# Turning three of the four blocks of normed tokens by a round trip through DRAM and VectorE

## The chip, the cores and the metric

The kernel runs on one core of one Trainium2 chip. The core has TensorE (matrix products and transposes, rows PE and PEld in the profile), VectorE (DVE), ScalarE (ACT), GpSimd (POOL, used here only to issue DMAs) and SyncE (SP, the queue that issues most DMAs), an on-chip memory of 128 partitions (SBUF), an accumulator memory of 8 banks (PSUM) and DRAM behind 16 DMA engines. The metric is device time of one execution in microseconds (us); smaller is better.

## The reference, cut to what matters

One decoder layer over 2048 tokens of width 1024, all in fp32. The change touches only the first line below, and how its result reaches the projection `h @ w_cols`.

```python
h = rms_norm(x, norm_mix_g[i])            # x * rsqrt(mean(x*x) + eps) * g, over the 1024 features
z = h @ w_cols                            # 1024 -> 2560 columns
...                                       # token shift, RWKV-7 heads and banded attention on z
x = x + jnp.concatenate([rwkv_out, swa_out], axis=-1) @ w_out[i]
u = rms_norm(x, norm_mlp_g[i])
x = x + jnp.square(jax.nn.relu(u @ w_ff_up[i])) @ w_ff_down[i]
e = rms_norm(p[i] @ ple_proj[i], ple_norm_g[i])
x = x + e * jax.nn.sigmoid(x @ ple_gate[i])
return rms_norm(x, final_norm_g)
```

## The kernel before

**Tiling.** The 2048 tokens are 4 blocks of 512 (`BLOCKS`, `TBK`), each block 4 tiles of 128 tokens (`TPB`). Three generators hold the work of every engine: `norm`/`proj` (a block's normalisation and input projection), `mix` (RWKV and attention of one 128-token tile, 26 steps) and `fin` (everything behind, per block). `whole_program` runs `norm(0)` and `proj(0)` alone; then `proj(1)`, `proj(2)`, `proj(3)` beside the mixes of tiles 0 to 3, in an order given by the table `BESIDE_PROJ`; then each `fin` beside the next block's mixes. Every engine follows the same order, each in its own queue, and semaphores join them.

**The projection.** `proj(b)` has 20 chunks `f`, each 128 output columns over 512 tokens. Precision comes from three products per feature group (high x high, low x high, high x low), so a chunk is 24 matmuls of 512 columns (L588, L591, L592). Its weights land in one of four buffers `wraw_f` (SP, L379, three chunks ahead); ScalarE rounds them to `w_hi` (L966), VectorE takes the rest as `w_lo` (L1289), both for chunk `f + 1` while TensorE works on chunk `f`. TensorE's `begin` waits for `w_lo`. Behind the chunk, ScalarE copies the PSUM bank (L1031), and for the first 14 chunks VectorE makes the token shift (L1333, L1338, L1340, L1342); SP stores the result to `zT` (L439). In the mix, steps stand between chunks; a step that needs VectorE waits for it.

**The next block's normalisation inside `proj(b)`, b = 0 to 2.** At f = 3 to 6 ScalarE sums the squares of tile j = f - 3 and takes the root (L972, L974), VectorE scales the tile (L1293, L1295) into `e`, whose memory is named `stage_f` in the trace. Behind chunks 10, 12, 14 and 16 stands a *round* r = 0 to 3: TensorE transposes 8 squares of 128x128 (`norm_round`, L558) from `e` to two PSUM banks (feature groups k = 2r, 2r + 1); ScalarE takes the high part with the gain (`norm_high`, L980, 2 instructions), VectorE the low part (`norm_low`, L1300, 2 instructions). These are 12 rounds in all. Block 0 is turned in `norm(0)` (L566), outside the rounds. In the text "block 1" is what `proj(0)` normalises, "block 2" what `proj(1)`, "block 3" what `proj(2)` does.

**In-order queues.** On ScalarE, `high` of the next chunk's weights stands right behind `norm_high`; on VectorE `low` of them stands behind `norm_low`, and the mix's next step behind `low`. GpSimd issues only the loads of `p` (L1279), by 32x32 blocks, each turned by VectorE (`V.transpose`, which turns each 32x32 square in place of it; L1641).

Of the kernel before, what the change touches and what calls it, by code (L numbers as in the profile page):

```python
# [13 lines left out]
P = 128  # L14
SEQ, D, PLE, FF = 2048, 1024, 256, 4096
DK = D // P
# [222 lines left out]
def finish_layer(nc, x, p, mixT, out, params, consts, ple_g, final_g, w_out, w_up, w_down, w_ple, w_gate, first_block):  # L239
# [3 lines left out]
    with ExitStack() as ctx:  # L243
# [86 lines left out]
        norm_pe, norm_act, norm_dve = Marks(sem("norm_pe"), NORM_PE), Marks(sem("norm_act"), NORM_ACT), Marks(sem("norm_dve"), NORM_DVE)  # L330
        proj_pe, proj_act, proj_dve = Marks(sem("proj_pe"), PROJ_PE), Marks(sem("proj_act"), PROJ_ACT), Marks(sem("proj_dve"), PROJ_DVE)
# [35 lines left out]
        with nc.Block() as block:  # L367
            @block.sync
            def _(sp):
# [11 lines left out]
                def load_x_tiles(b):  # L381
                    for j in range(TPB) if b else (0, 2):
                        if b:
                            sp.wait_ge(*norm_dve.done(b - 1, f"xn{j}"))
                        sp.dma_start(xr[:, j, :], x[b * TBK + j * P:b * TBK + (j + 1) * P, :]).then_inc(x_tile_in[j], 16)
# [46 lines left out]
                def proj(b):  # L432
                    for f in range(ZT):
                        load_weights(proj_chunk(b, f) + 3)
                        yield
                        if f == 0 and b < BLOCKS - 1:
                            load_x_tiles(b + 1)
                        sp.wait_ge(*(proj_dve.done(b, f"zs{f}") if f < RWT else proj_act.done(b, f"copy{f}")))
# [31 lines left out]
                def fin(b):  # L470
# [7 lines left out]
                    for i in range(8):  # L478
                        chunk()
                        yield  # L480
                        if i == 0:
                            if b:
                                sp.wait_ge(*fin_dve.done(b - 1, "x_add1_3"))
                            else:
                                sp.wait_ge(*norm_dve.done(BLOCKS - 1, "xn3"))
# [52 lines left out]
            def _(pe):  # L538
# [11 lines left out]
                def norm_round(b, r):  # L550
                    if r == 0:
                        for j in range(TPB):
                            pe.wait_ge(*norm_dve.done(b, f"xn{j}"))
                    else:
                        pe.wait_ge(*norm_dve.done(b, f"lo{2 * r - 1}"))
                    for k in (2 * r, 2 * r + 1):
                        for j in range(TPB):
                            mm = T.transpose(ps[:, norm_bank(b, k), j * P:(j + 1) * P], e[:, j, k * P:(k + 1) * P], ident)  # L558
                    mm.then_inc(norm_pe.mark(f"turn{r}"), 1)

# [10 lines left out]
                def proj(b):  # L571
                    hi, lo = hT[b % 2]
                    for f in range(ZT):
# [23 lines left out]
                        if b < BLOCKS - 1 and f in (10, 12, 14, 16):  # L597
                            norm_round(b + 1, f // 2 - 5)
# [355 lines left out]
            def _(act):  # L954
# [13 lines left out]
                def norm_sums(b, j):  # L968
                    act.wait_ge(x_tile_in[j], 16 * (b + 1))
                    if b and j == 0:  # L970
                        act.wait_ge(*norm_pe.done(b - 1, "turn3"))
# [5 lines left out]
                def norm_high(b, r):  # L977
                    act.wait_ge(*norm_pe.done(b, f"turn{r}"))
                    for k in (2 * r, 2 * r + 1):
                        S.activation(hT[b % 2][0][:, k, :], ps[:, norm_bank(b, k), :], ACT.Copy, scale=gain_of[0][:, k:k + 1]).then_inc(  # L980
# [290 lines left out]
            def _(pool):  # L1271
                for b in range(BLOCKS):
# [510 lines left out]
```

## Time and profile before

| | us |
|---|---|
| median of 3 runs (2709.26 to 2710.2) | 2709.49 |
| the profiled execution | 2710.33 |
| its span in the trace | 2708.4 |
| TensorE busy | 2668.9 (99%) |
| VectorE busy | 1764.9 (65%) |
| ScalarE busy | 1098.6 (41%) |
| GpSimd busy | 13.1 (0%) |
| mean granted clock of TensorE | 0.996 of full speed |

The span is one execution, its rows start at 0; the 1.9 us between span and time lie around it. A row of a timeline gives start and length in us, engine, line and operation, and in square brackets how long the engine sat idle before it and on whom it waited. "x8" behind a row means that eight like instructions are merged in it, and its length is that of all. Matmuls overlap in a pipeline, so the pace of TensorE is read from start to start.

### The profile page before, as it was taken

The numbers are of one execution on the slowest core, as the hardware profiler recorded it, in microseconds if no ns is written. First come the engines' busy times: TensorE is split into PE (matmuls) and PEld (weight loads), VectorE is DVE, ScalarE is ACT, GpSimd is POOL, SyncE is SP. The second block draws the span as 40 slices with busy tenths as digits, with TensorE's granted clock in tenths as the row PEclk, the third lists the DMA queues.
The fourth block names the chain that finished last, engine by engine and source line by source line (L and its number), as shares of the span: only waits on it lengthen the run. The fifth ranks groups of instructions, "written<-read, shape, count | busy, mean of one in ns | idle before, by whom it ended". The sixth has DMA issues, their size and how long they took to land.

```text
span 2708.4 us, 57582 instructions
## 1 busy us (share of the span) xinstructions
PE 2668.9 (99%) x25170; PEld 2162.0 (80%) x25170; DVE 1764.9 (65%) x3045; ACT 1098.6 (41%) x1862; POOL 13.1 (0%) x20
## 2 busy tenths in 40 slices
PE   8999999999999999999999999999999999999998
PEld 6877787787878878878788878887878788888886
DVE  5477887857777674776785756867767565444345
ACT  4354444345333433653334325543434254232235
POOL 0000000000000000000000000000000000000000
PEclk9999999999999999999999999999999999999999
DMA  6554544463333333352332433533332345333332
GB/s 193 154 171 140 159 128 129 124 209 96 91 104 115 91 103 117 138 141 83 107 103 84 116 96 134 162 93 103 90 104 78 98 133 156 97 100 94 97 106 78
DMA packets 374854, 319.14 MB, mean 118 GB/s; under 512 B 48939, under 2 KB 326604, under 8 KB 374604
## 3 DMA queue, kind: packets, MB, share of 16 engines
q1 hardware_dynamic: 370160, 310.53, 38.3%
q8 instruction: 198, 3.24, 0.5%
q0 software_dynamic: 768, 2.10, 0.4%
q10 hardware_dynamic: 3676, 2.84, 0.4%
q14 instruction: 52, 0.43, 0.0%
HBM read 277.65 MB, written 38.14 MB: 117 GB/s over the span
## 4 chain that ended last, share of the span: by engine, by line
PE 79%; ACT 1%; DVE 1%; issue 0%; ACTq 0%
PE ps L815 14%; PE ps L818 13%; PE ps L819 13%; PE ps L857 9%; PE ps L860 9%; PE ps L861 8%; PE ps L700 2%; PE ps L672 1%; PE ps L828 1%; PE ps L771 1%; PE ps L611 1%; PE ps L588 1%; PE ps L592 1%; PE ps L591 1%; PE ps L625 1%; PE ps L748 1%
## 5 line engine op out<-in xcount | busy, mean ns | idle before, releaser
L1289 DVE TENSOR_TENSOR w_lo<-wraw_f,w_hi 128x1024 fp32r<-128x1024 f32 x408 | 497.2, 1219 | 339.9 <-ACT w_hi L966 338.5
L966 ACT ACTIVATE w_hi<-wraw_f 128x1024 fp32r<-128x1024 f32 x408 | 430.2, 1054 | 589.9 <-PE ps L815 500.5
L815 PE MATMUL ps<-w_hi,h_hi 128*128 128x512 f32 x1280 | 509.4, 398 | 0.0
L818 PE MATMUL ps<-w_lo,h_hi 128*128 128x512 f32 x1280 | 499.3, 390 | 0.0
L819 PE MATMUL ps<-w_hi,h_lo 128*128 128x512 f32 x1280 | 498.9, 390 | 0.0
L857 PE MATMUL ps<-act_hi,w_hi 128*128 128x512 f32 x1024 | 412.8, 403 | 1.6 <-DVE w_lo L1289 1.4
L860 PE MATMUL ps<-act_lo,w_hi 128*128 128x512 f32 x1024 | 399.9, 390 | 0.0
L861 PE MATMUL ps<-act_hi,w_lo 128*128 128x512 f32 x1024 | 398.9, 390 | 0.0
L1158 ACT ACTIVATE h_hi<-tmp 128x512 fp32r<-128x512 f32 x128 | 80.9, 632 | 511.8 <-DVE tmp L1633 511.8
L815 PEld LDWEIGHTS ps<-w_hi,h_hi 128*128 128x128 f32 x1280 | 240.3, 188 | 55.1 <-issue 5.2
L819 PEld LDWEIGHTS ps<-w_hi,h_lo 128*128 128x128 f32 x1280 | 240.3, 188 | 51.8
L818 PEld LDWEIGHTS ps<-w_lo,h_hi 128*128 128x128 f32 x1280 | 240.5, 188 | 46.7
L857 PEld LDWEIGHTS ps<-act_hi,w_hi 128*128 128x128 f32 x1024 | 192.1, 188 | 48.3 <-issue 4.1
L861 PEld LDWEIGHTS ps<-act_hi,w_lo 128*128 128x128 f32 x1024 | 192.3, 188 | 41.5
L860 PEld LDWEIGHTS ps<-act_lo,w_hi 128*128 128x128 f32 x1024 | 192.4, 188 | 35.8
L1636 DVE TENSOR_TENSOR h_lo<-tmp,h_hi 128x512 fp32r<-128x512 f32 x128 | 88.6, 692 | 156.0 <-ACT tmp L1159 156.0
L1633 DVE SCALAR_TENSOR_TENSOR tmp<-ps,stage_f 128x512 f32<-128x512 f32 x128 | 88.2, 689 | 120.3 <-PE ps L861 117.6
L588 PE MATMUL ps<-act_hi,w_hi 128*128 128x512 f32 x320 | 129.7, 405 | 4.3 <-DVE w_lo L1289 4.0
L588 PE MATMUL ps<-h_hi,w_hi 128*128 128x512 f32 x320 | 129.5, 405 | 0.5 <-DVE h_lo L1300 0.5
L815 PE MATMUL ps<-w_hi,act_hi 128*128 128x512 f32 x320 | 126.3, 395 | 0.1
L591 PE MATMUL ps<-h_lo,w_hi 128*128 128x512 f32 x320 | 125.6, 393 | 0.0
L591 PE MATMUL ps<-act_lo,w_hi 128*128 128x512 f32 x320 | 125.6, 393 | 0.0
(227 smaller groups left out, 3743.2 us busy)
## 6 DMA issues: line engine op xcount, KB each, us to landing
wraw_f<-in_w_ff_up SPq DMA_DIRECT2D x256, 256.0 KB, 3.4
wraw_f<-in_w_ff_down SPq DMA_DIRECT2D x128, 512.0 KB, 3.9
wraw_f<-in_w_in SPq DMA_DIRECT2D x80, 512.0 KB, 4.4
zT<-tmp SPq DMA_DIRECT2D x80, 256.0 KB, 2.1
wraw_f<-in_w_out SPq DMA_DIRECT2D x32, 512.0 KB, 4.3
wraw_f<-in_w_gate SPq DMA_DIRECT2D x32, 512.0 KB, 3.8
zs<-zT SPq DMA_DIRECT2D x16, 896.0 KB, 5.8
h_lo<-mixT SPq DMA_DIRECT2D x4, 2048.0 KB, 9.0
```

The source lines that it names most:

```text
L588: mm = T.matmul(dst, wh, hi[:, k, :], start=(k == 0), stop=False)
L591: T.matmul(dst, wh, lo[:, k, :], start=False, stop=False)
L815: mm = T.matmul(ps[:, j, :], ah, wh, start=(first and k == 0), stop=False)
L818: T.matmul(ps[:, j, :], ah, wl, start=False, stop=False)
L819: mm = T.matmul(ps[:, j, :], al, wh, start=False, stop=(final and k == 1))
L857: mm = T.matmul(ps[:, bank, :], wh, act_hi[:, k, :], start=(k == 0), stop=False)
L860: T.matmul(ps[:, bank, :], wh, act_lo[:, k, :], start=False, stop=False)
L861: mm = T.matmul(ps[:, bank, :], wl, act_hi[:, k, :], start=False, stop=(k == DK - 1))
L966: S.activation(w_hi[:, n % 2, :], raw[:, n % 4, :], ACT.Copy).then_inc(w_hi_done, 1)
L1289: V.tensor_tensor(w_lo[:, n % 2, :], raw[:, n % 4, :], w_hi[:, n % 2, :].bitcast(F32), ALU.subtract).then_inc(w_lo_done, 1)
L1633: V.scalar_tensor_tensor(tmp[:, i % 2, :], ps[:, up_bank(g, i), :], 0.0, inv_row, ALU.max, ALU.mult).then_inc(fin_dve.mark(f"relu{g}_{i}"), 1)
L1636: V.tensor_tensor(h_lo[:, i, :], tmp[:, i % 2, :], h_hi[:, i, :].bitcast(F32), ALU.subtract).then_inc(fin_dve.mark(f"h_lo{g}_{i}"), 1)
```

## The change

`norm_round` is gone: TensorE makes no transposes for blocks 1 to 3 (12 rounds of 8, 96 transposes). In their place:

- SP stores each scaled tile `e[:, j, :]` (512 KB) to a new DRAM tensor `xn` at f = 4 to 7, 4 stores a block.
- GpSimd waits for all four stores and loads the block back into `e`, in 4 DMAs of 32 partitions by 128 pieces of 32 elements (128 bytes), 512 KB each, so that a 32x32 square of the tile stands where its turned square belongs.
- VectorE waits for these loads at f = 10 (`xn_in`) and turns 32x32 squares: two instructions of 128x512 a round, into `xr` (the tile buffer of `x`, named `x` in the trace). These are 24 instructions in all.
- ScalarE's `norm_high` waits for VectorE's turn in place of TensorE's, and reads `xr` in SBUF in place of PSUM. VectorE's `norm_low` of a round moves one round later, ahead of that round's turns; the last one moves behind chunk 17.
- The loads of the next block's `x` wait for `lo7` (the last low part) in place of the scaled tiles, since `xr` is in use until then.

```diff
@@ SP, in proj
+                        if b < BLOCKS - 1 and 4 <= f < 4 + TPB:
+                            sp.wait_ge(*norm_dve.done(b + 1, f"xn{f - 4}"))
+                            sp.dma_start(xn[b, (f - 4) * P:(f - 3) * P, :], e[:, f - 4, :]).then_inc(xn_stored[f - 4], 16)
@@ TensorE, in proj
                         if b < BLOCKS - 1 and f in (10, 12, 14, 16):
-                            norm_round(b + 1, f // 2 - 5)
                             yield
@@ ScalarE, norm_high
-                    act.wait_ge(*norm_pe.done(b, f"turn{r}"))
+                    act.wait_ge(*(turn_dve.done(b - 1, f"turn{2 * r + 1}") if b else norm_pe.done(0, f"turn{r}")))
                     for k in (2 * r, 2 * r + 1):
-                        S.activation(hT[b % 2][0][:, k, :], ps[:, norm_bank(b, k), :], ACT.Copy, scale=gain_of[0][:, k:k + 1]).then_inc(
+                        S.activation(hT[b % 2][0][:, k, :], xT[:, k, :] if b else ps[:, norm_bank(b, k), :], ACT.Copy, scale=gain_of[0][:, k:k + 1]).then_inc(
@@ GpSimd, ahead of the loads of p
+                for b in range(BLOCKS - 1):
+                    for j in range(TPB):
+                        pool.wait_ge(xn_stored[j], 16 * (b + 1))
+                    blocks = xn[b].rearrange("(t i) (k a d) -> a i k t d", i=SUB, a=P // SUB, d=SUB)
+                    for a in range(P // SUB):
+                        pool.dma_start(in_blocks[sub32(a), :, :, :], blocks[a]).then_inc(xn_in, 16)
@@ VectorE, in proj
                         if b < BLOCKS - 1 and f in (10, 12, 14, 16):
-                            norm_low(b + 1, f // 2 - 5)
+                            if f == 10:
+                                dve.wait_ge(xn_in, 16 * (P // SUB) * (b + 1))
+                            else:
+                                norm_low(b + 1, f // 2 - 6)
+                            for k in (f - 10, f - 9):
+                                V.transpose(xT[:, k, :], in_blocks[:, k, :, :].rearrange("p t d -> p (t d)")).then_inc(turn_dve.mark(f"turn{k}"), 1)
                             yield
+                        if b < BLOCKS - 1 and f == 17:
+                            norm_low(b + 1, 3)
```

VectorE in `proj(0)`, from behind chunk 10 to behind chunk 12, before. `w_lo` is the low part of the next chunk's weights, the `act_lo` rows are block 1's low parts.

```order
L1342 COPY edge<-line 128x1
L1300 SCALAR_TENSOR_TENSOR act_lo<-ps,par,act_hi 128x512 [waits norm_act] x2
L1289 TENSOR_TENSOR w_lo<-wraw_f,w_hi 128x1024 [waits w_hi_done]
...
L1342 COPY edge<-line 128x1
L1300 SCALAR_TENSOR_TENSOR act_lo<-ps,par,act_hi 128x512 [waits norm_act] x2
L1289 TENSOR_TENSOR w_lo<-wraw_f,w_hi 128x1024 [waits w_hi_done]
```

The same stretch of VectorE in the changed kernel.

```order
L1346 COPY edge<-line 128x1
L1357 STREAM_TRANSPOSE x<-stage_f 128x512 [waits xn_in]
L1357 STREAM_TRANSPOSE x<-stage_f 128x512
L1293 TENSOR_TENSOR w_lo<-wraw_f,w_hi 128x1024 [waits w_hi_done]
...
L1346 COPY edge<-line 128x1
L1304 SCALAR_TENSOR_TENSOR act_lo<-x,par,act_hi 128x512 [waits norm_act] x2
L1357 STREAM_TRANSPOSE x<-stage_f 128x512 x2
L1293 TENSOR_TENSOR w_lo<-wraw_f,w_hi 128x1024 [waits w_hi_done]
```

The first round has two turns where two low parts were; from the second on a round has two low parts (of the round before) and two turns behind them.

ScalarE in `proj(1)`, behind chunk 16, before: `h_hi` are block 2's high parts, the `zs` rows are step 0 of the next tile's mix, for which TensorE waits.

```order
L1031 ACTIVATE tmp<-ps 128x512 [waits z_stored0,proj_pe]
L980 ACTIVATE h_hi<-ps,par 128x512 [waits norm_pe]
L980 ACTIVATE h_hi<-ps,par 128x512
L966 ACTIVATE w_hi<-wraw_f 128x1024 [waits w_used,raw_in2]
L1065 ACT_TABLE_LOAD
L1065 ACTIVATE zs<-zs 64x128 [waits rw_in]
L1066 ACT_TABLE_LOAD
L1066 ACTIVATE zs<-zs 128x128
```

The same in the changed kernel.

```order
L1029 ACTIVATE tmp<-ps 128x512 [waits z_stored0,proj_pe]
L978 ACTIVATE h_hi<-x,par 128x512 [waits turn_dve]
L978 ACTIVATE h_hi<-x,par 128x512
L962 ACTIVATE w_hi<-wraw_f 128x1024 [waits w_used,raw_in2]
L1063 ACT_TABLE_LOAD
L1063 ACTIVATE zs<-zs 64x128 [waits rw_in]
```

Nothing moved on ScalarE; the wait in front of the high parts is on VectorE (`turn_dve`) instead of TensorE (`norm_pe`).

## Rows read from the trace of the kernel before

**Rows 1.** The page: busy time by engine, and the chain that ended last
```profile
PE 2668.9 (99%) x25170; PEld 2162.0 (80%) x25170; DVE 1764.9 (65%) x3045; ACT 1098.6 (41%) x1862; POOL 13.1 (0%) x20
...
PE 79%; ACT 1%; DVE 1%; issue 0%; ACTq 0%
```

**Rows 2.** What TensorE waited for: us in total, times, longest (the longest entry)
```profile
PE ps L566 <- DVE stage_f L1295: 11.0, 3, 8.3
```

**Rows 3.** Timeline of TensorE at the first two rounds of block 1
```profile
81.18 1.04 PE L558 MATMUL ps<-con,stage_f 128*128 128x128 f32 x8
...
92.96 1.03 PE L558 MATMUL ps<-con,stage_f 128*128 128x128 f32 x8
```

**Rows 4.** Timeline of ScalarE and VectorE around the first round of block 1
```profile
75.93 0.60 ACT L1031 ACTIVATE line<-ps 128x512 f32<-128x512 f32 x1 [3.89 <-PE ps L592]
...
81.38 0.60 ACT L1031 ACTIVATE line<-ps 128x512 f32<-128x512 f32 x1 [3.89 <-PE ps L592]
...
82.25 1.26 ACT L980 ACTIVATE act_hi<-ps,par 128x512 fp32r<-128x512 f32 x2 [0.28 <-PE ps L558]
...
83.41 1.05 ACT L966 ACTIVATE w_hi<-wraw_f 128x1024 fp32r<-128x1024 f32 x1
...
83.47 1.39 DVE L1300 SCALAR_TENSOR_TENSOR act_lo<-ps,par,act_hi 128x512 fp32r<-128x512 f32 x2
...
84.79 1.21 DVE L1289 TENSOR_TENSOR w_lo<-wraw_f,w_hi 128x1024 fp32r<-128x1024 f32 x1
```

**Rows 5.** One line's instructions: VectorE's turns of p; min/median/max ns
```profile
L1641 DVE STREAM_TRANSPOSE stage_f<-line x8: 668/686/705, 758.7 to 2384.9; 128x512 f32<-128x512 f32 x8
```

**Rows 6.** Timeline of VectorE and TensorE at the first round of block 2
```profile
217.03 1.37 DVE L1300 SCALAR_TENSOR_TENSOR h_lo<-ps,par,h_hi 128x512 fp32r<-128x512 f32 x2
...
220.86 0.31 PE L713 MATMUL ps<-work,bm 32*32 32x32 f32 x8
```

**Rows 7.** Timeline of ScalarE, VectorE, TensorE at the last round of block 2
```profile
261.58 1.27 ACT L980 ACTIVATE h_hi<-ps,par 128x512 fp32r<-128x512 f32 x2 [0.71 <-PE ps L558]
...
263.45 1.40 DVE L1300 SCALAR_TENSOR_TENSOR h_lo<-ps,par,h_hi 128x512 fp32r<-128x512 f32 x2
...
266.74 0.31 ACT L1066 ACTIVATE zs<-zs 128x128 f32<-128x128 f32 x1
...
267.10 0.37 PE L637 MATMUL ps<-zs,lora 64*128 64x128 f32 x1
```

**Rows 8.** Timeline of VectorE, ScalarE, TensorE behind round three of block 3
```profile
397.74 1.41 DVE L1300 SCALAR_TENSOR_TENSOR act_lo<-ps,par,act_hi 128x512 fp32r<-128x512 f32 x2
...
397.86 0.43 ACT L1054 ACTIVATE work<-work,neg 128x160 f32<-128x160 f32 x1 [0.26 <-DVE gap L1382]
...
399.62 1.04 ACT L966 ACTIVATE w_hi<-wraw_f 128x1024 fp32r<-128x1024 f32 x1
...
401.07 1.18 DVE L1289 TENSOR_TENSOR w_lo<-wraw_f,w_hi 128x1024 fp32r<-128x1024 f32 x1
...
404.81 0.75 PE L700 MATMUL ps<-work,small 32*32 32x32 f32 x64
...
421.41 0.88 PE L619 MATMUL ps<-work,v_win 32*64 32x128 f32 x40
```

**Rows 9.** GpSimd's loads of p: issues in a timeline, then issue to landing
```profile
546.21 3.31 POOL L1279 DMA_DIRECT2D line<-in_p  x4 [545.77 <-DVE edge L1342]
...
DMA to landing us min/median/max: 4.5/6.3/10.1
```

**Rows 10.** SP's queue at chunk 7 of `proj(0)`; the page's row of a like store
```profile
62.11 0.55 SPq L379 DMA_DIRECT2D wraw_f<-in_w_in  x1
...
out_y<-stage_f SPq DMA_DIRECT2D x16, 512.0 KB, 2.7
```

**Rows 11.** TensorE's longest later wait, and one of three slices behind it (PEclk third from last)
```profile
162.48 0.77 PE L588 MATMUL ps<-act_hi,w_hi 128*128 128x512 f32 x1 [3.67 <-DVE w_lo L1289]
...
164.00:165.00 1.00, 1.00 (x4) 0.81 (x3) 0.96 (x4) 0.98 (x2) 0.00 (x0) 0.50 0.03 8
```

More of the change, by code:

```diff
@@ L330, in finish_layer @@
         norm_pe, norm_act, norm_dve = Marks(sem("norm_pe"), NORM_PE), Marks(sem("norm_act"), NORM_ACT), Marks(sem("norm_dve"), NORM_DVE)
+        turn_dve = Marks(sem("turn_dve"), upto("turn", DK))
+        xn_stored, xn_in = [sem(f"xn_stored{j}") for j in range(TPB)], sem("xn_in")
+        xn = nc.dram_tensor("xn", [BLOCKS - 1, TBK, D], F32, kind="Internal")
+        in_blocks = e[:, :, :].rearrange("p j d -> p (j d)").rearrange("p (k t d) -> p k t d", k=DK, d=SUB)
+        xT = xr[:, :, :].rearrange("p j d -> p (j d)").rearrange("p (k t) -> p k t", k=DK)
         proj_pe, proj_act, proj_dve = Marks(sem("proj_pe"), PROJ_PE), Marks(sem("proj_act"), PROJ_ACT), Marks(sem("proj_dve"), PROJ_DVE)
@@ L383, in load_x_tiles @@
                         if b:
-                            sp.wait_ge(*norm_dve.done(b - 1, f"xn{j}"))
+                            sp.wait_ge(*norm_dve.done(b - 1, f"lo{DK - 1}" if b > 1 else f"xn{j}"))
                         sp.dma_start(xr[:, j, :], x[b * TBK + j * P:b * TBK + (j + 1) * P, :]).then_inc(x_tile_in[j], 16)
@@ L484, in fin @@
                             else:
-                                sp.wait_ge(*norm_dve.done(BLOCKS - 1, "xn3"))
+                                sp.wait_ge(*norm_dve.done(BLOCKS - 1, f"lo{DK - 1}"))
                             sp.dma_start(xr[:, :, :], x[b * TBK:(b + 1) * TBK, :].rearrange("(j p) d -> p j d", p=P)).then_inc(x_in, 16)
@@ L548, in begin @@
                     return n % 2
[L550 to L559, printed above, removed]
                 def norm(b):
@@ L969, in norm_sums @@
                     act.wait_ge(x_tile_in[j], 16 * (b + 1))
-                    if b and j == 0:
-                        act.wait_ge(*norm_pe.done(b - 1, "turn3"))
+                    if b == 1 and j == 0:
+                        act.wait_ge(*norm_pe.done(0, "turn3"))
+                    elif b and j == 0:
+                        act.wait_ge(*turn_dve.done(b - 2, f"turn{DK - 1}"))
                     S.activation(e[:, j, :], xr[:, j, :], ACT.Square, accum_out=stat[:, 0, j:j + 1]).then_inc(norm_act.mark(f"ss{j}"), 1)
@@ L1299, in norm_low @@
                         dve.wait_ge(*norm_act.done(b, f"hi{k}"))
[L1300 removed]
+                        V.scalar_tensor_tensor(hT[b % 2][1][:, k, :], xT[:, k, :] if b else ps[:, norm_bank(b, k), :], gain_of[0][:, k:k + 1],
                                                hT[b % 2][0][:, k, :].bitcast(F32), ALU.mult, ALU.subtract).then_inc(norm_dve.mark(f"lo{k}"), 1)
```

1 line of the change is left out of this document (removed).

## The prediction

> **What bounds the kernel now.** I read the page first: TensorE is busy for 99% of the span, and in the chain that ended last it holds 79% against 1% each for ScalarE and VectorE [rows 1]. Next the list of what TensorE waited for: its largest entry is 11.0 us at the very start, ahead of any of this work [rows 2]. So every microsecond taken from TensorE counts, and every wait given to it counts as well. Then the timelines of the rounds, because the question is not what the transposes cost but who stands ready when they are gone.
>
> **What is removed.** From the first to the second round of block 1 TensorE takes 92.96 - 81.18 = 11.78 us, for 8 transposes and two chunks [rows 3]. A chunk without a round takes 81.38 - 75.93 = 5.45 us [rows 4]. A round is thus 11.78 - 10.90 = 0.88 us of TensorE, and 12 rounds are **10.6 us**. TensorE's wait for ScalarE's and VectorE's work on turned data was hidden under the next chunk.
>
> **What is added on VectorE.** 24 turns of 128x512. Like instructions took 686 ns [rows 5], so a round's pair is about 1.37 us, and 16.5 us in all on an engine busy for 65% of the span [rows 1]. By share that is free. By order it isn't, and this is the core of the forecast. Before, TensorE turned, ScalarE made the high parts (a pair, 1.26 us) and the next `w_hi` (1.05), while VectorE did its token shift; `w_lo` (1.21) ended at 86.0 [rows 4], ahead of the chunk that needs it. Now VectorE must finish the token shift and the turns before ScalarE may begin the pair, and the next `w_hi`, then `w_lo`, stand behind it. TensorE's chunk starts only after that.
>
> **Block 1, first round.** Without transposes the chunk begins at 81.18 and the next one should at 81.18 + 5.45 = 86.6. VectorE is free at 83.47 [rows 4]. Turns 1.37, high pair 1.26, `w_hi` 1.05, `w_lo` 1.21 and 0.1 for handing over give 88.5: TensorE waits **1.9 us**. **Second round**: VectorE is free 83.47 - 81.18 = 2.3 us after the next chunk began, but now two low parts (1.39 [rows 4]) stand ahead of the turns: 2.3 + 1.4 + 1.4 + 1.3 + 1.05 + 1.2 + 0.1 = 8.7 against 5.45, a wait of **3.2 us**. Third and fourth: chunks from 14 on have no token shift, VectorE turns while TensorE still works on the chunk, and nobody waits. Block 1: 1.9 + 3.2 - 4 x 0.88 = **+1.6 us**, if the data is there.
>
> **Block 2.** The mix runs beside it, and its steps stand behind `w_lo` on VectorE. In the first round the two turns take the place of two low parts (1.37 each [rows 6]), but VectorE then waits for high pair and `w_hi`, 1.26 + 1.05 = **+2.3 us**, and TensorE's mix step at 220.86 follows VectorE directly [rows 6]; the 0.88 saved just ahead of it is swallowed. The second and third round stand in a stretch that TensorE bounds and give 2 x 0.88 back. In the last, ScalarE's high pair started at 261.58; now it must follow VectorE's low parts and turns, which begin at 263.45: 263.45 + 1.4 + 1.37 = 266.2, 4.6 later. Behind it stand `w_hi`, two table loads and the functions on `zs`, for which TensorE's step waited: they ended at 267.05, it began at 267.10 [rows 7]. VectorE gets there about 1.1 sooner, since the two rounds before saved time; 4.6 - 1.1 = **+3.5 us** for rounds two to four. Block 2: **+5.8 us**.
>
> **Block 3.** Here VectorE is nearly always busy between the rounds, so what it loses stays lost. I carried VectorE, ScalarE and TensorE forward by the durations of their rows. Behind round one VectorE is 2.3 late as above, TensorE 0.6; behind round two, with 1.4 more of turns, VectorE 3.3 and TensorE 2.1. Round three costs most: low parts now begin at 397.74 + 3.3 = 401.0, turns end at 403.8, high pair at 405.0, then the exponentials of the attention (399.62 - 397.86 = 1.8), `w_hi` ends at 407.8 and `w_lo` starts there, where it stood at 401.07: VectorE 6.7 late, and the mix step of TensorE at 404.81 is 5.6 late [rows 8]. Round four adds a pair of turns more; TensorE's step at 421.41 [rows 8] comes **7.4 us** late, transposes already taken off.
>
> **The round trip.** The last store is issued behind the weight load of chunk 7, at 62.7; like ones land after 2.7 us [rows 10], so GpSimd starts at about 66. VectorE wants the data at 83.5: **17.5 us** of room. In blocks 2 and 3 the same count gives about 28 and 24 us. The price isn't in the trace; the nearest rows are the loads of `p`, 32x32x32 each, a quarter of these. Four of them were issued in 3.3 us and landed 6.3 us after issue (4.5 to 10.1) [rows 9], so a set took about 2.5 + 6.3 = 8.8 us. Lower bound: pieces beyond a quarter are free, 8.8 us, no wait. Upper bound: all of it scales, 4 x 8.8 = 35 us, 17.5 late in block 1, 7 in block 2, 11 in block 3. If only issue scales (4 x 3.3 = 13.2) and the last lands 6 to 10 later, it is 19 to 23. I take 22.5, nearer to that since the DMA engines serve many issues at once: **+5 us** in block 1 and none later. The Trainium skill (DMA: Bandwidth & Descriptors, "Anatomy of one DMA") gives a GpSimd DMA about 2.0 us plus bytes over 436 GB/s, whatever its pieces; as an estimate that is 3.2 us for each of these, the data is in time, and this term is 0. The rows for `p` stand against it: 128 KB by that formula would be 2.3 us, and they took 6.3.
>
> **The clock.** Behind TensorE's one long wait after the start (3.67 us) the granted clock was 0.50, that is 1.2 GHz, in this slice and in the one on either side of it, 3 us [rows 11], which costs about 1.6 us. Block 1's first wait (1.9 + 5) is longer than that, and block 2's or 3's may be; I take two such episodes, **+3.2 us**. None is the lower bound, five (8) the upper.
>
> **Sum.** 1.6 + 5.8 + 7.4 + 5 + 3.2 = +23.0 us, in which the 10.6 of transposes are already taken off. On the profiled execution's 2710.33 that is 2733.3; against the median 2709.49, from which it stands 0.8 off, **2732.5 us**. The later loads of `x` and SP's extra issues (4 a block, 0.55 us each as for a weight load [rows 10]) are taken at nothing: SP issues two DMAs in a chunk of 5.45 us, weights are loaded three chunks ahead, and `x` of the next block is loaded long before f = 3. If weights came late, TensorE would wait for `w_lo` in chunks without a round.
>
> **Rivals.**
> - *The order costs, but VectorE's slack gives half of it back*: ScalarE's in-order wait is real, yet my carrying forward of block 3 adds up waits that the mix may swallow. Then blocks 2 and 3 give about 6.5 instead of 13.2, the data is 2 late and the clock falls once: 1.6 + 6.5 + 2 + 1.6 = +12, 2721. For it: TensorE had little wait in these blocks, so margins that I can't see may exist.
> - *The data comes late everywhere*: the pieces of 128 bytes set the time, 35 us a block. 17.5 + 7 + 11 = 35.5 in place of 5: about +55, 2765. It decides once a block's loads take over 17.5 us, and over 24 and 28 in the others. For it: four times the pieces of `p` beside the weights.
> - *Faster*: ScalarE's and VectorE's margin covers the longer chain, only the transposes go: 2709.5 - 10.6 = 2699. It needs the chain from VectorE's token shift to `w_lo` (4.9 us) to fit in 5.45 less 2.3; the rows say no, unless the high parts are much faster from SBUF.
> - *Within 0.2%*: order costs about 10 and covers the gain, with data in time: 2710.
> - *It doesn't do what it says*: the order of TensorE shows all 96 transposes gone; no chance.
>
> **How the numbers follow.** Forecast 2732 (all terms, 2724 to 2745) 0.57; half given back 0.15; late everywhere 0.12; faster 0.09; within 0.2% 0.07. The likeliest gives 2732. A range of 2712 to 2762 holds the first two and the larger part of the third: about 0.8. A measurement tells 0.2% (5.4 us) from no change; faster by more 0.09, within 0.08, slower 0.83.
>
> **What would show it.** In the profile after: no L558; TensorE waits for `w_lo` in `proj(0)` at two places, 2 to 7 us and 3 us; ScalarE's high parts wait for VectorE's turns, not for TensorE; VectorE waits for the DMA of `stage_f` only once, in block 1, by some 5 us; TensorE waits on `zs` of tile 2's mix for over 3 us; from 430 us on (shifted) nothing has changed. Wrong would be: VectorE's wait for the data is zero or over 10 us, TensorE has no wait behind chunk 12 of `proj(0)`, or time is lost after the last round.

## The result, and the profile after

The changed kernel takes 2745.41 us (median of 5 runs, 2739.31 to 2751.0), the kernel before beside it 2709.49: a ratio of 1.0131, with a 95% interval of 1.012 to 1.0142. It is slower, by 36 us in the median. The profiled execution is one of its quicker ones, 2741.17 us with a span of 2739.2; against the profiled 2710.33 (span 2708.4) it shows 30.8 us. The readings below divide these 30.8; the runs spread wider than those before (12 us against 2), so some 4 us of the median have no trace.

The page after, busy time by engine and the chain, beside [rows 1]:

```profile
PE 2666.7 (97%) x25074; PEld 2156.2 (79%) x25074; DVE 1782.7 (65%) x3069; ACT 1098.9 (40%) x1862; POOL 34.4 (1%) x32
...
PE 78%; ACT 1%; DVE 1%; issue 0%; ACTq 0%
```

The 96 transposes are gone (25170 to 25074 matmuls), and VectorE has its 24 turns more. But TensorE's busy time fell by 2.2 us only, where 10.6 us of transposes went. The other 8.4 us is TensorE doing the same work more slowly, and nearly all of it is the clock, as the slices below show. The wait list of TensorE after (what waited, what it waited for, us in total, times, longest) tells where the rest is:

```profile
PE ps L585 <- DVE w_lo L1293: 21.2, 6, 9.8
PE ps L633 <- ACT zs L1064: 5.4, 2, 5.1
PE ps L696 <- DVE small L1501: 4.8, 3, 2.7
PE ps L709 <- DVE work L1534: 3.8, 2, 2.3
```

In the kernel before the same four lines (there L588, L637, L700, L713) had 4.0, 0.3, 2.0 and 0.4 us, 6.7 in all, and now they have 35.2. With two waits that were not there (1.4 us for an issue at L696 and 1.1 us for `bm` at L680) that is 31.0 us of new waits. 31.0 - 10.6 + 8.4 = 28.8 of 30.8; the rest lies in smaller waits (0.8 us more at L731, 0.5 at L615, 0.2 at L563).

Where they stand, in TensorE's timeline (start, length, instruction, idle ahead of it and what ended it):

```profile
96.83 0.79 PE L585 MATMUL ps<-h_hi,w_hi 128*128 128x512 f32 x1 [9.77 <-DVE w_lo L1293]
...
113.23 0.50 PE L585 MATMUL ps<-h_hi,w_hi 128*128 128x512 f32 x1 [2.94 <-DVE w_lo L1293]
...
235.85 0.69 PE L709 MATMUL ps<-work,bm 32*32 32x32 f32 x32 [2.34 <-DVE work L1534]
...
285.69 0.58 PE L633 MATMUL ps<-zs,lora 64*128 64x128 f32 x1 [5.10 <-ACT zs L1064]
...
397.14 0.50 PE L585 MATMUL ps<-h_hi,w_hi 128*128 128x512 f32 x1 [3.21 <-DVE w_lo L1293]
...
428.96 0.88 PE L696 MATMUL ps<-work,small 32*32 32x32 f32 x64 [2.66 <-DVE small L1501]
```

The first of them is block 1's first round. What released it is read from VectorE's and ScalarE's timelines:

```profile
91.90 1.30 DVE L1357 STREAM_TRANSPOSE x<-stage_f 128x512 f32<-128x512 f32 x2 [8.06 <-DMA stage_f<-xn]
95.55 1.23 DVE L1293 TENSOR_TENSOR w_lo<-wraw_f,w_hi 128x1024 fp32r<-128x1024 f32 x1 [2.35 <-ACT w_hi L962]
```
```profile
93.24 1.33 ACT L978 ACTIVATE act_hi<-x,par 128x512 fp32r<-128x512 f32 x2 [10.97 <-DVE x L1357]
94.48 1.04 ACT L962 ACTIVATE w_hi<-wraw_f 128x1024 fp32r<-128x1024 f32 x1
```

So this is the chain that the prediction drew beside [rows 4]: data, turns, high pair, `w_hi`, `w_lo`, TensorE. VectorE waited 8.06 us for the data, and the data is late for a reason that GpSimd's timeline shows:

```profile
68.90 5.44 POOL L1275 DMA_DIRECT2D stage_f<-xn  x3 [68.46 <-DMA xn<-stage_f]
83.20 1.77 POOL L1275 DMA_DIRECT2D stage_f<-xn  x1 [8.87 <-issue]
```

GpSimd writes three of the four loads in 5.44 us, stops for 8.87 us with nothing in the profile to wait for, and writes the fourth. In block 2 it stopped 5.74 us behind two, in block 3 5.87 us behind one. The landing times, from the page's rows of line L1275 and L445 (min/median/max us from issue to landing, first the loads, then the stores):

```profile
DMA to landing us min/median/max: 6.5/8.8/12.6
```
```profile
DMA to landing us min/median/max: 5.0/5.6/7.2
```

The clock, in slices of 1 us behind TensorE's first wait (PEclk is the third number from the end):

```profile
97.00:98.00 1.00, 1.00 (x3) 0.81 (x4) 0.96 (x2) 0.28 (x1) 0.00 (x0) 0.50 0.00 0
98.00:99.00 1.00, 1.00 (x4) 0.81 (x3) 0.66 (x3) 0.78 (x1) 0.00 (x0) 0.50 0.00 0
...
100.00:101.00 1.00, 1.00 (x4) 0.81 (x3) 0.10 (x2) 0.00 (x0) 0.00 (x0) 0.50 0.70 190
101.00:102.00 1.00, 1.00 (x5) 0.75 (x4) 0.00 (x0) 0.00 (x0) 0.00 (x0) 0.65 1.08 321
```

TensorE is back at work, at 1.2 GHz, for 4.9 us. Slices of this kind stand at four more places, behind the waits at 174, 286, 397 and 429. Apart from the start (16 to 24 us, in both kernels) the kernel before has them at one place up to 460 us, that of [rows 11], which answers to the one at 174. Adding up, slice by slice, TensorE's busy share times what the clock lacks to 1.00 gives 2.4 us behind the wait at 97, 1.9 at 286, 1.7 at 397 and 1.7 at 429: 7.7 of the 8.4 us. The other 0.7 isn't told.

Last, *lateness*: each `w_lo` instruction of VectorE, one per weight chunk, starts so much later than the same one in the kernel before (worked out from VectorE's timelines of both). It is 11.2 us behind block 1 (0.3 of it was there ahead of the first round), 22.1 behind block 2, 31.1 behind block 3, and 31.1 still when `proj` and the mixes are over. Block 1 costs 10.9, block 2 10.9, block 3 9.0, and nothing is lost or won later.

### The profile page after: what moved, and what is told of

The parts are those of the page before. It is cut to its first block, busy times and chain, and to the rows that moved or that the text cites. A ratio compares the mean times of both kernels' runs of the same rounds, so it can differ in the third digit from the quotient of the medians.

```text
span 2739.2 us, 57438 instructions
## 1 busy us (share of the span) xinstructions
PE 2666.7 (97%) x25074; PEld 2156.2 (79%) x25074; DVE 1782.7 (65%) x3069; ACT 1098.9 (40%) x1862; POOL 34.4 (1%) x32
## 4 chain that ended last, share of the span: by engine, by line
PE 78%; ACT 1%; DVE 1%; issue 0%; ACTq 0%
PE ps L811 14%; PE ps L815 13%; PE ps L814 13%; PE ps L853 9%; PE ps L857 8%; PE ps L856 8%; PE ps L696 1%; PE ps L668 1%; PE ps L824 1%; PE ps L767 1%; PE ps L585 1%; PE ps L607 1%; PE ps L589 1%; PE ps L588 1%; PE ps L621 1%; PE ps L744 1%
## 5 line engine op out<-in xcount | busy, mean ns | idle before, releaser
L856 PE MATMUL ps<-act_lo,w_hi 128*128 128x512 f32 x1024 | 399.3, 390 | 0.0
L588 PE MATMUL ps<-h_lo,w_hi 128*128 128x512 f32 x320 | 127.7, 399 | 0.0
L589 PE MATMUL ps<-h_hi,w_lo 128*128 128x512 f32 x320 | 127.1, 397 | 0.0
```

The lines of the kernel that those rows point to most:

```text
L588: T.matmul(dst, wh, lo[:, k, :], start=False, stop=False)
L589: mm = T.matmul(dst, wl, hi[:, k, :], start=False, stop=(k == DK - 1))
L856: T.matmul(ps[:, bank, :], wh, act_lo[:, k, :], start=False, stop=False)
```

## The experiments

The first four ask which half of the change costs: the order of the work or the traffic. Lateness is read below as above, the run's `w_lo` instructions against those of the kernel before.

**1. The order without the round trip.**

```diff
-                            sp.dma_start(xn[b, (f - 4) * P:(f - 3) * P, :], e[:, f - 4, :]).then_inc(xn_stored[f - 4], 16)
...
-                        pool.dma_start(in_blocks[sub32(a), :, :, :], blocks[a]).then_inc(xn_in, 16)
...
-                                dve.wait_ge(xn_in, 16 * (P // SUB) * (b + 1))
+                                dve.wait_ge(*norm_dve.done(b + 1, f"xn{TPB - 1}"))
```

> The changed kernel without the round trip: no stores to xn, no loads back; VectorE turns the 32x32 squares of the scaled tile where it lies, so blocks 1 to 3 are projected from wrongly placed features (that part of the computation is changed), with the same number and shape of instructions on VectorE and ScalarE. Order theory (ScalarE's high parts and the next w_hi stand behind VectorE's turns, and TensorE waits): the 5 + 5.8 + 7.4 of order without late data, 1.6 + 5.8 + 7.4 = 14.8 over before, plus one slow-clock episode at most: 2722 to 2728. Transfer theory (the loss comes from the DMAs: late data, and weights held up by them): 10.6 of transposes gained, 2699 to 2704. In between it says how the loss is shared.

Measured: 2728.57 us (ratio 1.0076, 1.0062 to 1.0089), at the upper end of the order theory's 2722 to 2728. TensorE's waits in the places of the changed kernel:

```profile
88.16 0.50 PE L582 MATMUL ps<-h_hi,w_hi 128*128 128x512 f32 x1 [1.62 <-DVE w_lo L1284]
...
102.28 0.50 PE L582 MATMUL ps<-h_hi,w_hi 128*128 128x512 f32 x1 [2.94 <-DVE w_lo L1284]
...
274.18 0.58 PE L630 MATMUL ps<-zs,lora 64*128 64x128 f32 x1 [5.06 <-ACT zs L1061]
```

The order alone costs some 20 us in the median and 18.2 by lateness: 0.1 behind block 1, 10.6 by the end of block 2 (10.5 for block 2 itself), 7.6 for block 3. With data there, block 1's first wait is 1.62 us and not 9.77; the second is the same 2.94 to the hundredth, and so is, nearly, the wait for `zs`. These two belong to the order. Block 1 lost 10.9 us in the changed kernel and 0.3 here (it began 0.2 early): the late data cost 10.6 there, 8.15 us of longer wait and the 2.4 us of clock behind it.

**2. The round trip without the order**: the kernel before, with the stores, and with the loads into `xr`, where nobody reads them.

```diff
+                            sp.dma_start(xn[b, (f - 4) * P:(f - 3) * P, :], e[:, f - 4, :]).then_inc(xn_stored[f - 4], 16)
...
+                        pool.dma_start(in_blocks[sub32(a), :, :, :], blocks[a]).then_inc(xn_in, 16)
```

> The kernel before, which turns on TensorE as ever, with the round trip beside it and nobody who needs it: the same 12 stores of 512 KB by SP and the same 12 loads by GpSimd in 128-byte pieces, into the tile buffer x, which is free then; only the next loads of x wait for them. Order theory: the transfers by themselves cost nothing that TensorE sees, 2708 to 2712. Transfer theory: weights and stores of zT are held up by the small pieces, over 5 us slower, 2715 or more.

Measured: 2721.9 us (ratio 1.0044, 1.0031 to 1.0057). The order theory's 2708 to 2712 is wrong here, the transfer theory's "2715 or more" holds: transfers that no engine reads cost 12 to 13 us. SP's queue and ScalarE show how, near block 3's loads (first SP's timeline, then ScalarE's, then VectorE's):

```profile
367.18 7.14 SPq L475 DMA_DIRECT2D mixT<-rw  x1
374.37 0.66 SPq L447 DMA_DIRECT2D zT<-tmp  x1
375.07 3.82 SPq L382 DMA_DIRECT2D wraw_f<-in_w_in  x1
```
```profile
379.62 1.06 ACT L975 ACTIVATE w_hi<-wraw_f 128x1024 fp32r<-128x1024 f32 x1 [5.04 <-DMA wraw_f<-in_w_in]
```
```profile
380.71 1.23 DVE L1306 TENSOR_TENSOR w_lo<-wraw_f,w_hi 128x1024 fp32r<-128x1024 f32 x1 [5.06 <-ACT w_hi L975]
```

The store of `mixT` is an issue of 0.72 us in the kernel before (at 361.04) and a weight chunk's one of 0.55. Here they hold SP for 7.14 and 3.82 us; the weights are behind them in the same queue; ScalarE waits 5.04 us for a chunk. The page's DMA row of the window from 60 to 110 us, in tenths, stood at 9 from 70 to 101 us without a break (the kernel before, in the same window, goes up and down between 0 and 9), and the `w_in` chunks of the window from 185 to 235 landed in 6.5 us where 4.3 stood before. By lateness 1.9 us were lost at block 1, 4.2 at block 2 and 6.2 at block 3.

**3. ScalarE's high parts behind its next `w_hi`.**

```diff
                         high(proj_chunk(b, f) + 1)
+                        if b < BLOCKS - 1 and f in (11, 13, 15, 17):
+                            norm_high(b + 1, (f - 11) // 2)
                         yield
...
                         if b < BLOCKS - 1 and f in (10, 12, 14, 16):
-                            norm_high(b + 1, f // 2 - 5)
                             yield
```

> The changed kernel with one thing moved: on ScalarE the high parts of a round stand behind the next chunk's w_hi, not ahead of it (behind it they are needed by nobody for a chunk). Order theory: TensorE's wait in block 1's second round (2.9) and some 2.3 of every wait that ran over w_hi go, in block 1's first round too, where late data stays: 8 to 14 us less than the changed kernel, 2731 to 2738, and in the last round of block 2 the wait for the functions on zs stays (5.1), since the high parts still stand ahead of them. Transfer theory: no difference, 2739 to 2751.

Measured: 2732.42 us (ratio 1.0089, 1.0075 to 1.0102). By the medians 13 us come back from moving, in each round, two ScalarE instructions past one; between the two profiled executions, and by lateness, it is 7.8 us (31.1 to 23.3). TensorE's wait at block 1's second round is gone; the first is 8.76, since it hangs on the data, and that for `zs` 4.60.

**4. Block 1 alone in the new way**, blocks 2 and 3 turned on TensorE.

```diff
+                        if b < BLOCKS - 1 and f in (10, 12, 14, 16):
+                            if b:
+                                norm_round(b + 1, f // 2 - 5)
```

> The round trip and VectorE's turns for block 1 alone, the only one without a mix beside it; blocks 2 and 3 are turned on TensorE as before. If the loss is spread as in the changed kernel's trace (VectorE's w_lo stands 12 us late behind block 1 and 31 at the end), 2709.5 + 11 = 2719 to 2722. If late data and clock of block 1 were the whole loss (blocks 2 and 3 even), 2735 or more; if the loss sits only where the mix runs, 2710 or less.

Measured: 2718.95 us (ratio 1.0041, 1.0028 to 1.0053); waits of 10.23 and 2.94 us. Block 1 costs 10 us by itself (10.3 by lateness), nearly what it cost in the whole.

The next three put right what was found.

**5. High parts behind `w_hi`, no round trip** (the edits of 1 and 3 together).

> The changed kernel without the DRAM round trip (VectorE turns the normed tile as it lies, so blocks are turned in place and not exchanged: hT of blocks 1 to 3 holds other data than the reference's) and with ScalarE's high halves of a round moved behind its high half of the next weight chunk, as in the run with that order and the round trip. Order theory (what stands between two w_lo halves on VectorE and ScalarE makes the wait): the changed order without the trip cost 19 to 20 us; moving the high halves took 13 us from the changed kernel, of which some 3 are block 1's second round and some 6 lie in block 2 and its end. Expected 2714 to 2721 us, with no wait of TensorE at block 1's second round. Theory 'the 24 turns themselves (0.7 us each, 16.5 us in all) are the cost, wherever they stand': 2726 to 2730 us, as in the run with the changed order and no trip.

Measured: 2716.91 us (ratio 1.0029, 1.0017 to 1.004). The order theory holds again: 11.7 us below run 1. Block 1 is now a gain, 5.0 us by lateness (0.8 of it there ahead of the rounds), and just ahead of block 2's last round the kernel is 7.4 us ahead of the one before. Then it loses 9.8 us around one wait, and 4.6 us in block 3. ScalarE and TensorE at that wait:

```profile
258.75 1.33 ACT L975 ACTIVATE h_hi<-x,par 128x512 fp32r<-128x512 f32 x2 [4.05 <-DVE x L1349]
260.10 1.28 ACT L1061 ACT_TABLE_LOAD   x1
261.39 0.31 ACT L1061 ACTIVATE zs<-zs 64x128 f32<-64x128 f32 x1
261.72 1.28 ACT L1062 ACT_TABLE_LOAD   x1
263.01 0.31 ACT L1062 ACTIVATE zs<-zs 128x128 f32<-128x128 f32 x1
```
```profile
263.38 0.58 PE L630 MATMUL ps<-zs,lora 64*128 64x128 f32 x1 [4.60 <-ACT zs L1062]
```

This is what answers to [rows 7]: the high pair stands ahead of two table loads and two short functions, waits 4.05 us for VectorE's turns, and TensorE waits for what is behind it.

**6. All rounds later**, behind chunks 14 to 17, high parts behind `w_hi`, with the round trip.

```diff
+                        if b < BLOCKS - 1 and 15 <= f <= 18:
+                            norm_high(b + 1, f - 15)
...
+                        if b < BLOCKS - 1 and 16 <= f <= 19:
+                            norm_low(b + 1, f - 16)
+                        if b < BLOCKS - 1 and 14 <= f <= 17:
+                            if f == 14:
+                                dve.wait_ge(xn_in, 16 * (P // SUB) * (b + 1))
+                            for k in (2 * (f - 14), 2 * (f - 14) + 1):
...
```

> The changed kernel with the whole round trip, but the four rounds stand one behind each of chunks 14 to 17 (high halves behind the next w_hi, low halves one chunk on) in place of behind 10, 12, 14 and 16. In block 1 the data came 8 to 10 us late and TensorE waited 9.8 us. Theory 'late data is a large term in block 1 and a small one in 2 and 3': block 1's wait falls from 9.8 to under 3 us; the ends of blocks 1 to 3 get turns, highs and lows closer together, so some of it comes back there (VectorE's zs halves of chunks 17 to 19 late by 2 to 4 us a block). Expected 2724 to 2735 us. Theory 'order alone, data's arrival doesn't count': 2740 to 2748 us.

Measured: 2732.05 us (ratio 1.0084, 1.007 to 1.0097). In block 1 VectorE doesn't wait for the data any more, and the kernel is 5.0 us ahead of the one before. In block 2 the old wait of 4.60 is there, though another round causes it, and 15.7 us are lost between there and the last chunk of that projection. Block 3 then loses 10.4 us more, behind waits of 1.46 us at 425.31 and 4.63 us at 460.74, with the clock low after both. Behind the wait for `zs`, at 265.64, a part is the clock as well:

```profile
268.00:270.00 2.00, 2.00 (x11) 2.00 (x11) 1.06 (x4) 1.94 (x8) 0.00 (x0) 0.50 0.72 212
270.00:272.00 2.00, 2.00 (x8) 1.90 (x9) 1.97 (x9) 0.04 (x1) 0.00 (x0) 0.50 0.29 86
272.00:274.00 2.00, 2.00 (x6) 1.52 (x5) 2.00 (x4) 1.02 (x1) 0.00 (x0) 0.50 0.00 0
```

TensorE is busy without a gap, at 1.2 GHz, for some 9 us behind its wait.

**7. Block 1 alone, and later** (run 4 with rounds behind chunks 13 to 16 and the high parts behind `w_hi`).

> The round trip and VectorE's turns for block 1 alone, with the four rounds behind chunks 13 to 16 of block 0's projection; blocks 2 and 3 are turned on TensorE as in the kernel before. Block 1 alone in the changed order cost 10 us (2718.95), of which TensorE's waits were 10.2 and 2.9 against 3.9 us removed. With data in time and the highs behind w_hi: the four rounds of 0.88 us gone (-3.5), one late w_in chunk as in the run of the traffic alone (+1.6 to 1.8), a wait of 0 to 2 in place of 1.3. Expected 2706 to 2712 us. Rival 'block 1's order costs more than it saves even with data there': 2713 to 2718 us.

Measured: 2704.32 us (2703.13 to 2705.86 in 11 runs) against 2709.19: a ratio of 0.9983, 0.9974 to 0.9991. That is better than the 2706 to 2712 expected. It beats both kernels, by 4.9 us and by 41. Four rounds at 0.88 are 3.5 us, and the wait of [rows 11], 3.67 us, has become 2.40 since ScalarE and VectorE come to it earlier; together 4.8. The late weight chunk that was expected (1.6 to 1.8) didn't show. VectorE's turns stand at 101.8, 106.9 and so on without a wait for data.

**8. The traffic alone, in pieces of 1024 bytes** in place of 128.

```diff
-                    blocks = xn[b].rearrange("(t i) (k a d) -> a i k t d", i=SUB, a=P // SUB, d=SUB)
+                    blocks = xn[b].rearrange("(t i) (a c) -> a i t c", i=SUB, a=P // SUB)
```

> The kernel before with the round trip beside it as in the run of the traffic alone (stores of the normed tiles, four GpSimd loads per block, nothing read from them; the rounds stay on TensorE), but each load takes pieces of 1024 bytes in place of 128: the same bytes, queue, number of issues and waits, 512 pieces a load in place of 4096. In the run with 128-byte pieces (2721.9 us, 12 to 13 over the kernel before) the DMA row stood at 9 for as long as the loads ran, the software queue took 26 to 28% of the 16 engines over 50 us, w_in chunks landed in 6.5 us instead of 4.3, and ScalarE waited 3.4 and 5.0 us for them. Theory 'small pieces fill the DMA engines': 2708 to 2713 us, w_in chunks land in 4.3 to 4.8 us and no wait of ScalarE for one is longer than in the kernel before. Theory 'the bytes, the stores or GpSimd's issuing do it': 2717 to 2723 us.

Measured: 2719.03 us (ratio 1.0035, 1.0022 to 1.0048). My theory of the small pieces missed. GpSimd now writes four loads in 2.69 us and doesn't stop in any block, yet they land in 10.7 us (median, block 1) and SP is held up as before, here by three loads of `kappa_t`, where four had taken 2.83 us in the kernel before:

```profile
351.73 10.07 SPq L419 DMA_DIRECT2D kappa_t<-zT  x3
```

In the time the pieces' size isn't told, since the interval overlaps that of run 2; most of the cost is there without small pieces. In the traces it shows: around the three sets of loads the `w_in` chunks land in 4.9, 4.5 and 4.5 us (median), against 7.2, 6.5 and 6.1 in run 2, and block 1 loses 0.5 us in place of 2.0. What is left here is lost in block 2 (2.7 us) and around that issue in block 3 (5.1).

**9. The traffic's stores alone**, no loads.

> The kernel before with the four stores of 512 KB per block (normed tiles to DRAM) on SP's queue and no loads; nothing reads what is stored. The stores with loads of 128-byte pieces cost 12 to 13 us, with loads of 1024-byte pieces 10 us. Theory 'the loads fill the DMA engines and hold up SP's issues (a mixT store's issue took 7.1 us, a weight chunk's 3.8, where 0.7 and 0.55 stand in the kernel before)': without loads 2708 to 2712 us. Theory 'the stores on the weights' queue do it': 2715 to 2722 us.

Measured: 2709.49 us against 2709.32 (ratio 1.0001, 0.9992 to 1.001). The stores cost nothing. So the loads are the cost of run 2.

**10. The loads on SP** in place of GpSimd.

```diff
+                        if b < BLOCKS - 1 and f == 8:
...
+                            for a in range(P // SUB):
+                                sp.dma_start(in_blocks[sub32(a), :, :, :], blocks[a]).then_inc(xn_in, 16)
```

> The changed kernel with the four loads of 32x32 blocks issued by SP (the hardware queue that carries the weights) behind its chunk 8 in place of by GpSimd; nothing else is changed. In the changed kernel GpSimd stopped 8.9 us ahead of its fourth load, and the data came 22.5 us after the last store's end, 8.1 us too late for VectorE. Theory A 'GpSimd's stop makes the data late': SP issues four loads in 3 to 5 us, the data is there some 8 us sooner, block 1's wait falls from 9.8 to 1 to 4 us, 2733 to 2740 us. Theory B 'the 16384 pieces of 128 bytes fill the 16 DMA engines, by whatever queue they come': the data is as late as before, SP's queue is held up by 5 us or more so that weight chunks come late as well, 2743 to 2765 us.

Measured: 2742.78 us (ratio 1.0126, 1.0112 to 1.014). It lies between the two theories and, by the intervals, can't be told from the changed kernel; the traces show a part of each. SP's timeline, then TensorE's:

```profile
68.05 11.29 SPq L451 DMA_DIRECT2D stage_f<-xn  x4
```
```profile
90.77 0.79 PE L591 MATMUL ps<-h_hi,w_hi 128*128 128x512 f32 x1 [4.24 <-DVE w_lo L1293]
...
227.98 1.08 PE L702 MATMUL ps<-work,small 32*32 32x32 f32 x64 [6.16 <-DVE small L1501]
```

Without GpSimd's stop the turns start at 85.85 and not at 91.90, and block 1's wait falls from 9.77 to 4.24. But the four issues hold SP for 11.3 us, the `zT` store behind them takes 2.70 more, VectorE waits 20.8 us in all for such stores to free `tmp` (4.8 in the changed kernel), and in block 2 the 6.16 us take it back. By lateness block 1 costs 3.8 us less than in the changed kernel, block 2 4.3 more and block 3 2.2 more.

**11. Block 2's rounds away from the mix step**: behind chunks 11 to 14 there, 13 to 16 in blocks 1 and 3, with the round trip.

```diff
-                        if b < BLOCKS - 1 and 15 <= f <= 18:
-                            norm_high(b + 1, f - 15)
+                        if b < BLOCKS - 1 and 1 <= f - (13, 11, 13)[b] <= 4:
+                            norm_high(b + 1, f - (13, 11, 13)[b] - 1)
```

> The changed kernel with the whole round trip; the rounds stand behind chunks 13 to 16 for blocks 1 and 3 and behind chunks 11 to 14 for block 2 (high halves behind the next w_hi, low halves one chunk on). In the run with all rounds behind chunks 14 to 17 (2732 us) block 1 had gained 4 to 5 us and block 2's first two rounds nothing lost, but from the end of block 2's projection on 15.7 us were lost: ScalarE's high half stood ahead of the tanh of the mix step and waited 4.05 us for VectorE's turn, TensorE waited 4.6 us for the tanh, and its granted clock stayed at the lower level behind that. Theory 'the place of block 2's last rounds beside the mix step is what costs': with the rounds 2 to 3 chunks earlier the wait of 4.6 us is gone or under 1 us, and the time is 2716 to 2726 us. Rival 'VectorE and ScalarE have no room in block 2 wherever the rounds stand': a wait of like size turns up at another step, 2728 to 2735 us.

Measured: 2713.31 us (ratio 1.0016, 1.0007 to 1.0025), below the 2716 to 2726 expected and 32 us below the changed kernel, which differs from it by the places of 24 turns, 24 high parts and 24 low parts alone. The wait for `zs` is gone. ScalarE still waits for the turns in block 2, in its timeline:

```profile
223.14 1.33 ACT L978 ACTIVATE h_hi<-x,par 128x512 fp32r<-128x512 f32 x2 [4.26 <-DVE x L1359]
```

It waits about as long as in run 5 (4.05), but nothing that TensorE needs soon stands behind it. By lateness: block 1 -5.5 (0.8 of it there ahead of the rounds), block 2 +1.9, block 3 +6.6. SP's timeline at block 3 shows the loads at work:

```profile
357.45 6.04 SPq L475 DMA_DIRECT2D mixT<-rw  x1
...
364.27 2.54 SPq L384 DMA_DIRECT2D wraw_f<-in_w_in  x1
```

**12. The same without the round trip.**

> The run with the rounds behind chunks 13 to 16 (blocks 1 and 3) and 11 to 14 (block 2), 2713.3 us, without the DRAM round trip: no stores, no loads, VectorE turns the normed tile as it lies (blocks are turned in place and not exchanged, so hT of blocks 1 to 3 holds other data than the reference's). With the trip a mixT store's issue on SP took 6.0 us and a weight chunk's 2.5 us at block 3, and the w_lo halves there came 6.6 us later than at the end of block 2. Theory 'the loads cost beside the mix steps in this order too': 2701 to 2709 us, no SP issue over 2 us at that place, block 3 loses 0 to 4 us. Rival 'with the data in time the traffic is hidden, and block 3's loss is VectorE's and ScalarE's work alone': 2711 to 2715 us.

Measured: 2708.62 us against 2708.82 (ratio 1.0, 0.9991 to 1.0009), the upper end of what the first theory expected. No issue of SP is over 2 us at that place, and block 3 loses 4.2 us in place of 6.6. The traffic is thus worth some 4 to 5 us in this order (VectorE waits for no data in run 11 either). 1.5 us of it stand at the first loads of block 2, where one stretch of VectorE gets longer; the last section has the rows. And even with data that costs nothing, moving all twelve rounds gives nothing: block 3 gives back 4.2 of the 5.0 us that block 1's rounds bring.

## Why the prediction was right, and where it was short

The sign was right, and the median of 2745.4 lies within the range of 2712 to 2762, at the upper end of what the forecast's main case allowed (2724 to 2745); the point, 2732, was 13 us low. It isn't a lucky sum: all misses but one (block 1's order) are too small, and the mechanism shows in the trace. Point by point:

- **Removed, 10.6 us**: right as far as it was measured. In run 7 block 1's four rounds bring 3.7 us of lateness (-0.3 to -4.0), ahead of the wait at 157, where 4 x 0.88 = 3.5 were taken. The eight of blocks 2 and 3 have no measurement of their own.
- **The order is the core**: right, and shown by runs 1, 3 and 5: 18 to 20 us without any transfer, 11.7 of which come back when, in each round, two instructions on ScalarE go behind one (13.0 with the transfers, by the medians).
- **Block 1's waits**: 1.9 and 3.2 us were predicted, run 1 measured 1.62 and 2.94. For chains of instructions whose durations are all in the trace, adding up is good to 0.3 us. Block 1's net of +1.6 was too high all the same, run 1 lost 0.3: with the four rounds gone, the wait of [rows 11] shrank from 3.67 to 2.47 us, which the sum left out.
- **Block 2, +5.8**: the places were right, the size was not. By lateness run 1 lost 10.5 us there. At the first round the step allowed for 2.3 us once; two mix steps waited (1.30 and 2.33 us) and the clock fell behind the second, worth 1.7 us by the slices. At the last, there were 5.06 us of wait for `zs` in place of 4.6 - 1.1, and 2.0 of clock behind it.
- **Block 3, +7.4**: run 1 lost 7.6. The carrying forward held at its stations too: over the 10.6 us at the end of block 2, VectorE's 2.3, 3.3 and 6.7 us came out as 2.3, 3.3 and 6.7, TensorE's steps at 404.81 and 421.41 as 5.5 and 7.6 for 5.6 and 7.4. The changed kernel lost 9.0, with 1.8 us more in which VectorE waited for data: GpSimd began at 368.8, 5.6 us after the last store's issue at 363.2, and VectorE was free at 390.4, so the room was 21.6 us and not 24, and the set took 23.4.
- **Late data, +5**: the mechanism was right, the size was 8.06. The step that failed was "like ones land after 2.7 us": these stores landed in 5.6, so GpSimd began at 68.9 and not at 66. From there a set took 23.0 us to VectorE's start, where 22.5 were taken; this agreement has another make-up than I assumed, four issues of 1.8 us and a stop of 8.87. The Trainium skill (DMA: Bandwidth & Descriptors, "Anatomy of one DMA") has a formula by which the estimate was 3.2 us for each of these loads; beside the weights, as they ran here, the trace contradicts it: they landed in 8.8 us, 6.5 at the least.
- **The clock, +3.2**: short. The new places are four (97, 286, 397, 429) and not two, and TensorE's busy time says 8.4 us in all, the slices 7.7. I had counted waits of the prediction's own list longer than 3.67 us; the one at 429 lasted 2.66.
- **Transfers beside the weights at nothing**: this step had a gap. I had asked whether SP has time for its own issues (it has: run 9) and not what the loads on another queue do to the other engines. Run 2 prices them at 12 to 13 us where nothing else waits, runs 11 and 12 at 4 to 5. In the profiled execution of the changed kernel little of it is seen: against run 1, block 2 costs 0.4 us more and block 3 1.4 more, for which the wait for data is enough; no issue of SP near block 3's loads took over 2 us, and ScalarE waited 7.1 us for `w_in` chunks (17.1 in run 2, 8.5 before). What is seen is 1.6 us of lateness at block 2's first loads, which later waits swallow. The 4 us by which the median lies above the profiled execution have no trace, so how much of them is traffic stays open.

What was predicted to show it did show: no L558, two waits for `w_lo` in block 1 (9.77 where 2 to 7 was given, 2.94), one long wait of VectorE for `stage_f`, one for `zs` over 3 us, and nothing changed behind block 3. VectorE's second wait for data, 1.8 us in block 3, was not foreseen.

Of the rivals, "late everywhere" has the trip's time wrong (23 us, not 35), "half given back" has the slack wrong: the mixes swallowed none of it in block 3 (run 1: 7.6). "Faster" and "within 0.2%" fall with run 1, where the order alone costs 18 to 20 us.

## What to carry to other kernels

When work moves from a full engine to one with room, follow the in-order queue of each engine that it passes through: here the transposes' 10.6 us were real, but a VectorE turn ahead of ScalarE's high part, ahead of the weights' high and low parts, cost nearly three times that (run 1's 20 us are what is left after the gain), and a wait of some 4 us on ScalarE made TensorE wait 4.6 us (run 5) or not at all for what stood behind it (run 11). Take the part of such a change that has room by itself (block 1, where no mix runs beside it, gives 4.9 us) before giving up the whole. Price a transfer also by what it does to the issues of the queue that carries the weights.

## What the runs showed of the hardware that I had not expected

- An issue on SP isn't of fixed length. Beside GpSimd's loads a store's issue took 7.14 us and a weight chunk's 3.82, in place of 0.72 and 0.55 (run 2); in run 11 again 6.04 and 2.54. Up to some 3.5 us this happens without any such load: one took 2.88 us in the kernel before (at 150.55) and one 3.53 in run 12 (at 142.52), so it is the 6.04 and 7.14 that stand out.
- GpSimd's issuing and VectorE aren't independent. Four instructions of a mix step that take 1.31 or 1.32 us together in the kernel before take 2.98 in the changed kernel, where GpSimd issues block 2's first two loads beside them. VectorE before and after, GpSimd beside it, and TensorE's wait behind it:

```profile
192.81 1.32 DVE L1372 TENSOR_SCALAR work<-work 32x512 f32<-32x512 f32 x4
```
```profile
203.98 2.98 DVE L1383 TENSOR_SCALAR work<-work 32x512 f32<-32x512 f32 x4
```
```profile
202.70 3.54 POOL L1275 DMA_DIRECT2D stage_f<-xn  x2 [117.73 <-DMA xn<-stage_f]
```
```profile
211.16 0.50 PE L585 MATMUL ps<-act_hi,w_hi 128*128 128x512 f32 x1 [1.95 <-DVE w_lo L1293]
```

  They take 2.87, 2.77 and 2.79 us in runs 2, 6 and 11, where the loads stand at the same place, 1.57 with loads of 512 pieces (run 8), and 1.31 or 1.32 where GpSimd issues nothing there: without the loads (runs 1, 9, 12) and with block 1's alone (run 4). The bytes in flight don't do it: in run 2 the next four of the kind take 1.31 us at 216.47, when GpSimd is done issuing (at 210.5) and its loads, which land in 11.5 us (median), are still on their way. So GpSimd's issuing is the cause; by what mechanism isn't shown.
- GpSimd stopped for 5.5 to 11.4 us between loads of 4096 pieces, waiting for nothing that the profile shows, behind the third in block 1, the second in block 2 and the first in block 3; with 512 pieces a load, each eight times as long (run 8), it didn't stop at all. So the pieces have to do with it; why it stops stays open.
- One load's issue took 1.76 to 2.19 us on GpSimd (0.65 to 0.76 with 512 pieces), and on SP 0.63 to 4.55 us, 2.85 in the median (run 10).
- The clock's fall isn't told by the length of one wait. One step of block 3's mix waits 2.66 us both in the changed kernel (428.96) and in run 1 (415.55): behind it the clock fell in the first and stood at 1.00 in the second, where it fell behind a later wait, of 1.46 us (430.87). Behind block 1's 2.94 us it stood in the changed kernel (113.23) and fell in run 10 (107.76). Where it fell it stayed at 1.2 GHz for 3 to 7 us of work, and behind the wait for `zs` in runs 5 and 6 for some 9.
